# Prompt attention: the bisection's candidate is flipped with the mask as a pointer scalar

### What does this kernel compute?

```python
def indexer_scores(qi, wi, ki):
    dots = jnp.einsum('bqhd,bkd->bqhk', qi, ki) * IDX_DIM ** -0.5
    return jnp.einsum('bqhk,bqh->bqk', relu(dots), wi * IDX_HEADS ** -0.5)

def select_topk(scores, admissible, k):
    vals, idx = lax.top_k(jnp.where(admissible, scores, -jnp.inf), k)
    return idx, jnp.isfinite(vals)

    # in each block of 128 queries
    sc = indexer_scores(qi, wi, ki)
    idx, valid = select_topk(sc, kpos <= qpos, 256)
    out = sparse_attend(qa, kv[idx], valid)      # softmax over the chosen keys
```

### What does the change do?

A new function `flip` takes the place of `next_candidate` in prompt attention. Its only tensor is the candidate; the mask, 128x1, is read as a pointer scalar, one value for each partition. The bit of the step is an immediate, as before. An exclusive or takes the place of the or, and with 450 of the flips (steps 1 to 30) the operation goes from SCALAR_TENSOR_TENSOR to TENSOR_SCALAR, with 15 (step 31) from TENSOR_TENSOR to TENSOR_SCALAR. Step 0 is unchanged. The decode stage goes on using `next_candidate`.

```diff
+def flip(v, step, miss, cand):
+
+    if step == 0:
+        return v.tensor_scalar(cand, miss, 1 << (BITS - 2), None, ALU.bitwise_xor)
+    if step == BITS - 1:
+        return v.tensor_scalar(cand, cand, miss, None, ALU.bitwise_xor)
+    return v.tensor_scalar(cand, cand, miss, 1 << (BITS - 2 - step), ALU.bitwise_xor, ALU.bitwise_xor)
+
+
 def next_candidate(v, step, miss, cand):
@@
                     chained(n, count_at_least(v, ties[:, 0:W], scores[t % 3][:, 0:W], cand[:], count[:]))
                     chained(n, judge(v, step, count[:], miss[:]))
-                    chained(n, next_candidate(v, step, miss[:], cand[:]))
+                    chained(n, flip(v, step, miss[:], cand[:]))
```

### Where does the old version spend its time?

The page is one execution under the profiler, slowest core; times in us unless marked ns, Lnnn a source line. Parts: engine busy times, 40 slices in busy tenths (PEclk is TensorE's granted clock), DMA queues, the critical chain, the costliest instruction groups (busy, mean ns, idle before and its releaser), DMA issues. The chain is left out here.

```text
span 4692.6 us, 63624 instructions
## 1 busy us (share of the span) xinstructions
PE 4054.2 (86%) x24094; PEld 3251.2 (69%) x24094; DVE 2695.3 (57%) x4939; ACT 1872.1 (40%) x2789; POOL 949.0 (20%) x895
## 2 busy tenths in 40 slices
PE   7999367778887878978787898979999999999997
PEld 5878245455555555545456544869999999999997
DVE  4333189898899999897245433643344353443533
ACT  3333245565556665644422233113233243332331
POOL 0222333232223222300567620000000000000000
PEclk9999668899899999989898887989999999999998
DMA  3333310000000000000567841344544544444442
GB/s 138 117 123 107 116 38 24 28 21 17 17 17 17 12 17 17 5 8 5 213 197 215 272 144 68 126 140 112 142 110 122 140 122 124 126 125 134 122 130 64
DMA packets 460584, 444.93 MB, mean 95 GB/s; under 512 B 26584, under 2 KB 405155, under 8 KB 460340
## 3 DMA queue, kind: packets, MB, share of 16 engines
q1 hardware_dynamic: 403252, 256.73, 19.3%
q0 software_dynamic: 57104, 185.15, 11.9%
HBM read 371.71 MB, written 69.95 MB: 94 GB/s over the span
## 5 line engine op out<-in xcount | busy, mean ns | idle before, releaser
L507 DVE TENSOR_SCALAR_CACHE_REDUCE at_ties<-at_scores,at_cand 128x272 f32<-128x272 f32 (+14 forms) x480 | 685.1, 1427 | 9.1
L1550 PE MATMUL ff_ps<-ff_h_high,ff_w_high 128*128 128x412 f32 x1760 | 619.6, 352 | 25.1 <-DVE ff_w_low L1644 25.1
L1551 PE MATMUL ff_ps<-ff_h_low,ff_w_high 128*128 128x412 f32 x1760 | 615.9, 350 | 0.0
L1552 PE MATMUL ff_ps<-ff_h_high,ff_w_low 128*128 128x412 f32 x1760 | 613.5, 349 | 0.0
L1644 DVE TENSOR_TENSOR ff_w_low<-ff_w_raw,ff_w_high 128x2048 fp32r<-128x2048 f32 (+1 forms) x150 | 375.6, 2504 | 189.2 <-ACT ff_w_high L1599 189.1
L1599 ACT ACTIVATE ff_w_high<-ff_w_raw 128x2048 fp32r<-128x2048 f32 (+1 forms) x150 | 311.5, 2077 | 360.1 <-PE ff_ps L1552 357.9
L1011 ACT ACTIVATE at_probs<-at_probs,at_nmax 128x144 f32<-128x144 f32 (+15 forms) x256 | 310.3, 1212 | 333.3 <-DVE at_nmax L1091 332.5
L820 POOL TENSOR_TENSOR at_scores<-at_relu,at_scores 128x688 f32<-128x688 f32 (+18 forms) x175 | 293.5, 1677 | 723.5 <-ACT at_relu L1050 712.0
L1024 ACT ACTIVATE at_pT_sb<-tr 128x512 f32<-128x512 f32 x544 | 304.8, 594 | 338.0 <-PE tr L900 337.3
L880 PE MATMUL S<-at_kbT,at_queries_b 73*128 73x512 f32 (+16 forms) x768 | 306.7, 529 | 108.5 <-DMA at_kbT<-dram_KTD 37.7
L1550 PEld LDWEIGHTS ff_ps<-ff_h_high,ff_w_high 128*128 128x128 f32 x1760 | 331.4, 188 | 27.9 <-issue 26.0
(11 more groups left out here) (327 smaller groups left out, 7815.3 us busy)
## 6 DMA issues: line engine op xcount, KB each, us to landing
ff_w_raw<-in_w_gate SPq DMA_DIRECT2D x110, 512.0 KB, 4.0
ff_w_raw<-in_w_up SPq DMA_DIRECT2D x110, 512.0 KB, 5.3
ff_w_raw<-in_w_down SPq DMA_DIRECT2D x80, 704.0 KB, 6.1
out_PN<-pn POOLq DMA_DIRECT2D x17, 1000.0 KB, 6.2
at_q_raw<-dram_QTA SPq DMA_DIRECT2D x124, 128.0 KB, 2.8
x_in<-in_x_rows SPq DMA_DIRECT2D x17, 512.0 KB, 3.9
dram_HN<-x_in POOLq DMA_DIRECT2D x17, 512.0 KB, 7.7
dram_QTA<-qaiT POOLq DMA_DIRECT2D x17, 512.0 KB, 5.4
```

What stands on the lines that cost most here:

```text
L507: return v.tensor_scalar(out, x, cand.bitcast(F32), 0.0, ALU.is_ge, ALU.add, accum_out=cnt)
L1550: pe.matmul(out, w_high[p][:, w], high, start=first, stop=False)
L1551: pe.matmul(out, w_high[p][:, w], low, start=False, stop=False)
L1552: return pe.matmul(out, w_low[p][:, w], high, start=False, stop=last)
```

### How fast was the old version?

| what | value |
|---|---|
| time, median of 3 runs | 4690.65 us (4688.24 to 4692.84) |
| span of the profiled execution | 4692.6 us |
| TensorE matmuls busy over the whole span | 4054.2 us (86%) |
| VectorE busy | 2695.3 us (57%) |
| ScalarE busy | 1872.1 us (40%) |
| GpSimd busy | 949.0 us (20%) |
| count of the search in prompt attention, L507 | 480 times, 685.1 us |

### What happened to the run time?

New time over old: 0.996, so close to no change.

The changed kernel takes 4,673.4 us (median of 6 runs, 4,662.3 to 4,682.28), the kernel before on the same chip 4,690.7 us. The ratio is 0.996, with an interval of 0.9948 to 0.9972: 17.3 us faster, or 13 to 24 us by that interval. The profiled execution has a span of 4,671.9 us.

The account below looks back on a forecast made before the run. VectorE, busy 1,444.69 of 1,602 us, was taken to bound the attention stage. Stalls -77 and pointer +29 us left about 50 us with the last steps' flips; nine tenths, 45, off 4,690.65 gave 4,646 us, range 4,622 to 4,668.

Parts of the forecast that it names:

- The stalls end: Attention stage: 450 flips, mean 329 ns against median 159, no longer stall beside GpSimd with one tensor: -77 us.
- The pointer's price: Attention stage: reading the pointer scalar makes a flip about 224 ns where the median was 159: +29 us.
- VectorE's work falls by about 50 us: Attention stage: 48 us leave VectorE's queue, and the 15 flips of the last steps add a few microseconds.
- Nine tenths of it arrive: Of about 50 us off VectorE's queue in the attention stage, 45 us reach the end; VectorE waits more for TensorE.
- The way to the other side: One-tensor flip with pointer still waits for GpSimd; pointer adds 29 us: about 4,718 us; slower by over 0.2%: chance 0.07.

### Why was the prediction right in its direction and wrong in its size?

The change made the kernel 17.3 us faster, from 4,690.7 to 4,673.4 us. The forecast was 4,646, with a range from 4,622 to 4,668.

**The stalls end: right.** The old flip, the operation that changes the search's candidate at each step, read two 128x1 tensors in SBUF and waited whenever GpSimd was in the middle of an operation; the forecast took 77 us for that from the gap between mean (329 ns) and median (159), and expected the form with one tensor to be free of it, as its neighbour of the same size was. The longest flip went from 3,611 to 217 ns. Reckoned with all 465 flips the stalls that went were 83.7 us. The Trainium skill, page "SBUF — State Buffer", section "Who interferes with whom", states that a VectorE instruction with two SBUF inputs contends with a GpSimd instruction that reads SBUF and that one with at most one SBUF input, outside the two-port modes, does not; this trace agrees, 3,611 ns for the one and 217 at most for the other.

**The pointer's price: right.** The forecast read 70 ns from another operation with and without a pointer, and made 29 us of it. The flip's median rose by 55 ns, 25.8 us in all; a flip with immediates alone took 153 ns, so the pointer costs 61.

**VectorE's work falls by about 50 us: right.** By its records it fell by 53.2 us.

**Nine tenths of it arrive: wrong, and this is the step that failed.** The forecast said that most of what leaves VectorE's queue shortens the stage, since TensorE's score banks come free only behind VectorE, and sized the share at nine tenths, 45 us. It was about a third: the stage became 16.2 us shorter. The main cause of the measured outcome is this: of the 53.2 us, 37.1 came back as VectorE's waits for the score banks that TensorE fills. VectorE had been busy for 90% of the stage, but that share said only how full it was, not that its work was last at every place. Its banks did not come free behind VectorE alone: in the kernel before, TensorE waited in 78 places for VectorE (220.5 us) and in 125 for ScalarE (80.0 us). Take a head as VectorE's two steps of the search and the logits behind them. In the 64 heads that had held 81.9 us of stall VectorE's idle time ahead of the logits grew from 14.9 to 44.8 us; in the 185 others from 118.6 to 125.3. At the start of the search 8.2 us of stalls behind GpSimd's splitting of keys and queries turned into one wait of 9.88 us for TensorE, which was waiting for the same splitting.

**Time taken or added evenly is not worth nine tenths either.** With the pointer left out of every flip, 29.0 us less work for VectorE and spread evenly, the kernel took 4,662.75 us, 10.7 less than the changed one; in its trace 15.5 us had come back as idle time ahead of the logits. With a small spare operation behind 285 of the changed kernel's flips, 53.5 us in even portions, it took 4,699.94 us, 26.5 more, and that idle time fell by 28.9 us. So VectorE's time is worth 37 to 50% here when it is spread evenly, each share known to within some 7 us of time, and from the kernel before to the flip without a pointer 82 us of VectorE's busy time went and 28 us, 34%, arrived.

**Whether the stalls were cheaper than other time of VectorE's stays open.** The kernel with the spare operations held as much of VectorE's time as the kernel before, in even portions instead of stalls, and took 9 us more. But its median clock was 0.919 against 0.922, and executions of the changed kernel alone took 4,662.3 us at 0.925 and 4,679.71 at 0.919, so the clock may account for all of the 9 us.

**TensorE's pace counts, and more work on it did not make the loss larger.** With one of the two passes of its split products left out in both kernels, meant to relieve it, the flip's gain was 15.6 us; with the same pass made twice, 24.2. The granted clock of the stage was 0.82 and 0.81 in the first pair, 0.88 in the unchanged kernels, 0.91 in the second. Leaving the passes out lengthened the search's stretch by 21.9 us with VectorE's work the same, all of it idle time ahead of the logits. Between the kernel before and the changed one the clock differed little, 0.88 in both profiled stages, and 0.922 and 0.920 as medians over all executions; by the two executions above 0.002 is worth about 6 us, an estimate, of the 28 us by which the gain fell short of the forecast. And a late bank is later at 1.2 GHz: in one head of a long tile four matmuls took 2.33 us at a granted clock of 0.58, where they had taken 1.45 at 1.00. How the 37 us divide between the order of the work and the clock stays open; no run changes the one and leaves the other.

**The way to the other side**, that the one-tensor form with a pointer would still wait for GpSimd (4,718 us), did not happen: the longest flip took 217 ns.

### What carries over to other kernels?

When an engine's stalls are counted as busy time, take them from the sum and ask at each place what the engine would wait for next: here a stall behind a third engine mostly coincided with work that held the next operand up too. A busy share of 90% with another engine at 79% and two buffers between them let a third to a half of the saved time through, not nine tenths. Turning small VectorE operations on two SBUF tensors beside a working GpSimd into one tensor and a pointer paid here, 17 us for 465 of them, even at 61 ns each.

### What did the runs show of the hardware that was not expected?

- **Less TensorE work made the kernel slower.** Leaving out half of the split products' matmuls raised the time of the kernel before from 4,690.9 to 4,716.59 us, as the granted clock of the stage fell from 0.88 to 0.82; making that half twice cost only 17 us (4,693.0 to 4,710.39), as it rose to 0.91. The Trainium skill, page "TensorE: Matmul & The Clock Gate", section "What's actually happening", says that the throttled state is the default and that activity releases it; these runs agree with it in both directions.
- **One-tensor operations can stall too, when they are wide.** The comparison that follows the search, one tensor and a pointer, took 1,295 ns for 2,064 columns, where the form that also counts took 2,358, so it runs at nearly twice the rate. And it is such a one that waited: 3,146 ns for 1,552 columns, where another comparison of that width took 1,028. GpSimd's subtraction was running when it was issued and ended 2.32 us later, 0.83 us before the comparison did. Such waits were seen down to 272 columns (1,104 ns, where another comparison of that width took 361). The rows are of the changed kernel, by form:

```profile
L546 DVE TENSOR_SCALAR at_ties<-at_scores,at_cand 128x1552 f32<-128x1552 f32 x1 | 3.1, 3146 | 0.0
...
L544 DVE TENSOR_SCALAR_CACHE_REDUCE at_ties<-at_scores,at_cand 128x2064 f32<-128x2064 f32 x1 | 2.4, 2358 | 0.0
...
L546 DVE TENSOR_SCALAR at_ties<-at_scores,at_cand 128x2064 f32<-128x2064 f32 x1 | 1.3, 1295 | 0.0
...
L549 DVE TENSOR_SCALAR at_ties<-at_ties,at_count 128x1552 f32<-128x1552 f32 x1 | 1.0, 1028 | 0.0
```

  The flip of 128x1 showed none of this in 465 executions (217 ns at most).
- **A part of the stalls moved.** The scan over the ties, 15 executions, went from 47.9 to 56.8 us, while the two comparisons beside it lost 5 us. In both traces the long ones are those that were issued while GpSimd was subtracting: 4,381 ns for 1,040 columns beside it, and 4,192 for 1,936 alone.
